# Input projection products split into two column halves of TensorE in a decoder trunk step

## The edit

Each product of a projection tile is issued as two products of 64 stationary columns. The first writes partitions 0 to 63 of the PSUM bank, the second 64 to 127; both read the same moving operand `xT[:, k, :]`. The semaphores stay on the second of the two.

```diff
-                    w = ring[:, n % RING, (k % 2) * 512 + j * P:(k % 2) * 512 + (j + 1) * P]
-                    last = mm(ps[:, bank, 0:NT], w, xT[:, k, :], start=k == 0, stop=k == KT - 1)
+                    c0 = (k % 2) * 512 + j * P
+                    for lo in (0, 64):
+                        last = mm(ps[lo:lo + 64, bank, 0:NT], ring[:, n % RING, c0 + lo:c0 + lo + 64], xT[:, k, :],
+                                  start=k == 0, stop=k == KT - 1)
```

## The program it belongs to

```python
proj = jnp.einsum('btd,dn->btn', x, w_in_l).astype(f32)      # x: 288 x 1024, w_in: 1024 x 3592
qa, ka, va, oa, ia, fa, qb, fb, ib, gb = jnp.split(proj, SPLIT_POINTS, axis=-1)
...                                                          # mLSTM and HGRN2 scans, chunkwise
x = _layernorm(ALPHA * x + concat(h_a, h_b) @ w_out_l)
ffn = moe(x)                                                 # 32 experts: gate, up, down, each 1024 x 1024
```

## The kernel as it stood

| what | value |
|---|---|
| time, median of 3 runs | 1200.2 us (1200.02 to 1201.63) |
| span of the profiled execution | 1199.7 us |
| TensorE busy | 1128.7 us, 94% |
| VectorE / ScalarE / GpSimd busy | 401.0 / 208.3 / 57.2 us |
| chain that ended last, by engine | PE 62%, DMA 26%, DVE 7% |
| chain, largest lines | L1240 39%, expert weight transfers 25%, L734 6%, L1125 3%, L1007 2% |
| L734 products, 128x288, 448 records | 117.7 us busy, mean 420 ns |
| L734 weight loads, 128x128, 448 records | 86.1 us busy, mean 196 ns |
| DMA rate, 40 slices of 30 us | 70 to 318 GB/s in the first 180 us, about 428 from 300 us on |

### Profiler output for the unedited kernel

How to read it: one execution, slowest core, us unless ns; L and a number is a source line. 1 busy time by engine, 2 the same in 40 slices (tenths; PEclk the granted TensorE clock), 3 DMA queues, 4 the chain that set the end, 5 groups by cost and what they waited for, 6 DMA issues and landing times.

```text
span 1199.7 us, 13344 instructions
## 1 busy us (share of the span) xinstructions
PE 1128.7 (94%) x5741; PEld 476.1 (40%) x5756; DVE 401.0 (33%) x626; ACT 208.3 (17%) x390; POOL 57.2 (5%) x69
## 2 busy tenths in 40 slices
PE   6899999999999999999999999999999999999996
PEld 5677775644333332333333333333333333232331
DVE  6976445642222123222222222222222322212213
ACT  4345332511010110010101010101010101020011
POOL 2200241200000000000000000000000000000000
PEclk9999999999999999999999999999999999999998
DMA  9652227699999999999999999999999999999994
GB/s 318 209 178 70 71 75 249 273 361 414 428 429 428 428 429 428 428 428 429 413 430 428 429 426 430 427 429 426 428 423 430 421 430 426 428 428 428 411 423 155
DMA packets 44636, 442.20 MB, mean 369 GB/s; under 512 B 5104, under 2 KB 5536, under 8 KB 18464
## 3 DMA queue, kind: packets, MB, share of 16 engines
q1 hardware_dynamic: 39712, 425.67, 85.0%
q0 software_dynamic: 4864, 15.64, 4.1%
HBM read 436.56 MB, written 4.73 MB: 368 GB/s over the span
## 4 chain that ended last, share of the span: by engine, by line
PE 62%; DMA 26%; DVE 7%; issue 1%; ACT 1%; SPq 1%; POOL 1%; DVEq 0%
PE ps L1240 39%; DMA four<-in_w_up 20%; PE ps L734 6%; DMA four<-in_w_gate 5%; PE ps L1125 3%; PE ps L1007 2%; DVE y_s L2271 2%; PE ps L1180 1%; PE ps L1216 1%; PE ps L762 1%; PE ps L1283 1%; DVE h_s L2267 1%; DMA V<-in_p_sample 1%; PE ps L1129 1%; PE ps L1234 1%
## 5 line engine op out<-in xcount | busy, mean ns | idle before, releaser
L1240 PE MATMUL ps<-ring,hTe 128*64 128x512 f32 x688 | 207.0, 599 | 5.1 <-issue 5.1
L1240 PE MATMUL ps<-four,xTe 128*64 128x512 f32 x608 | 181.4, 611 | 10.2 <-DMA four<-in_w_up 10.2
L1240 PE MATMUL ps<-ring,xTe 128*64 128x512 f32 x400 | 128.9, 598 | 1.4 <-DMA four<-in_w_gate 1.4
L734 PE MATMUL ps<-xT,ring 128*128 128x288 f32 x448 | 117.7, 420 | 5.0 <-ACT rows L1447 2.4
L1240 PE MATMUL ps<-four,xTe1b 128*64 128x512 f32 x352 | 112.5, 600 | 8.7 <-DMA four<-in_w_up 8.7
L1240 PEld LDWEIGHTS ps<-ring,hTe 128*64 128x64 f32 x688 | 59.1, 136 | 122.5 <-issue 122.0
L1240 PE MATMUL ps<-four,hTe 128*64 128x512 f32 x256 | 106.6, 599 | 0.0
L734 PEld LDWEIGHTS ps<-xT,ring 128*128 128x128 f32 x448 | 86.1, 196 | 31.2 <-issue 3.0
L2267 DVE TENSOR_SCALAR h_s<-ps 128x512 f32<-128x512 f32 x32 | 21.8, 683 | 193.5 <-PE ps L1240 193.5
L1240 PEld LDWEIGHTS ps<-four,xTe 128*64 128x64 f32 x608 | 51.2, 139 | 79.6 <-issue 79.4
L2239 DVE TENSOR_TENSOR xs<-xs,ps 128x512 f32<-128x512 f32 x56 | 38.5, 687 | 117.6 <-PE ps L1216 117.6
(11 more groups left out here) (446 smaller groups left out, 1087.5 us busy)
## 6 DMA issues: line engine op xcount, KB each, us to landing
four<-in_w_gate SPq DMA_DIRECT2D x44, 2048.0 KB, 17.6
ring<-in_w_down SPq DMA_DIRECT2D x41, 2048.0 KB, 15.8
four<-in_w_up SPq DMA_DIRECT2D x33, 2048.0 KB, 15.9
ring<-in_w_up SPq DMA_DIRECT2D x31, 2048.0 KB, 15.1
ring<-in_w_gate SPq DMA_DIRECT2D x18, 2048.0 KB, 12.6
four<-in_w_down SPq DMA_DIRECT2D x13, 2048.0 KB, 18.0
ring<-in_w_in SPq DMA_DIRECT2D x28, 512.0 KB, 5.7
ring<-in_w_down SPq DMA_DIRECT2D x10, 1024.0 KB, 16.3
```

What stands on the lines that cost most here:

```text
L734: last = mm(ps[:, bank, 0:NT], w, xT[:, k, :], start=k == 0, stop=k == KT - 1)
L1240: last = mm(ps[64 * q:64 * q + 64, bank0 + half, :], lhs(k, q), weights(stage, k, q)[:, half * 512:(half + 1) * 512], start=w == 2 and k = ...
```

## Timing with the edit

Run time stayed within half a per cent, up by 0.21%.

The changed kernel takes 1202.22 us (median of 20 runs) beside 1200.17 us for the kernel before on the same chip: ratio 1.0021, 95% interval 1.0014 to 1.0029. The medians lie 2.05 us apart; the ratio itself stands for 2.5 us, its interval for 1.7 to 3.5. The profiled execution has a span of 1201.9 us (1199.7 before).

A forecast was written before the change was run, and what follows sets the result against it. TensorE was taken to bound the mixer and DMA the expert stage behind it. About 18 projection tiles on the chain at 0.2 us each add 3.6 us, giving 1203.8 us, range 1200.0 to 1208.0.

The forecast's parts named there:

- Inside a tile nothing.: Inside a projection tile: doubled records cost nothing, as the two 64-column halves run side by side at 0.84 ns per column.
- 0.10 us is lost at a change to full width: Expert stage: the last pair stands 0.53 us ahead of the full-width product, where 0.43 is its pace.
- 0.27 for two changes: Mixer's small levels: of 0.82 us, full products take 0.50 and tiled streaming some 0.05, leaving 0.27 for two changes.
- 0.2 us a tile, 18 tiles, 3.6 us.: Mixer's chain of waits: about 18 projection tiles, each losing 0.2 us at changes of form, 3.6 us added.
- the upper value: Projection tiles on the mixer's chain: 18 at 0.27 us each, 4.9 us at most.
- A delay of the mixer reaches the end undiminished.: Expert stage behind the mixer: it streams weights at the DMA limit once buffers go, so the mixer's whole delay remains.
- The other side: Projection tiles: halves start early and hide loads, returning 0.04 us a boundary; about 1199 us or no change; faster 0.07.

## Looking back

### Why the prediction was right, and where its sum was too large

The prediction was slower by 3.6 us, 1203.8 us; the change made the kernel slower by 2.05 us, 1202.22 us, ratio 1.0021 (1.0014 to 1.0029), which stands for 2.5 us.

The mechanism is the predicted one, but the nearness of the two numbers is partly luck: the price of a change was taken a little too low and the number of new changes too high, and the two errors offset each other in part.

**The main cause.** TensorE loses time at each change between full-width products and column tiles, and the change put such changes around the projection tiles, which on the chain stand between full-width products. With full width on both sides a tile costs 0.30 us more: 0.10 ahead of it, 0.15 in its own start to start (3.88 to 4.03 us), 0.05 behind the first record after it (0.10 where products and not transposes follow, so 0.35 in all). Over the whole mixer that makes 2.50 us, once the differences of the granted clock are taken off. The proof is in two runs. When the level products between the tiles were split into halves as well, so that no full-width level stood beside a split tile any more, the kernel with split projection took 1199.77 us beside 1199.17 for the kernel before (ratio 1.0003, 0.9993 to 1.0013); with the levels split, splitting the projection took nothing that can be measured (1200.07 without it). And when only every other product of a tile was split, so that changes multiplied while fewer products were split, it took 1233.12 us beside 1199.21. Split only in the tiles behind TensorE's wait at 59 us, the kernel had the whole cost (ratio 1.0024).

**"Inside a tile nothing."** Right. The product stream is busy for 117.5 us with 896 records, 117.7 with 448, and two tiles in a row grow by 0.15 us together, as one does. Splitting into four quarters, four times the records, gave 1.0014 (1.0004 to 1.0024), not three times the cost.

**"0.10 us is lost at a change to full width" (from the expert stage) and "0.27 for two changes" (from the mixer's small levels).** Both sizes held, the second a little low. With every other product of a tile split, a pair of changes costs 0.35 us against the uniform pace of 0.2425 us a record: about 0.10 ahead of each new form, then 0.11 us behind the first full-width record and 0.05 behind the first halves. The weight loads explain the second part as far as the trace shows it: those of a new form do not run behind the old form's last records, but start with the form itself, after some 0.4 us of an idle load path, so the first load is not hidden. The Trainium skill, "TensorEngine Tiling (Array Packing)", Key Properties, says that a change of tiling mode, not only of the tile, drains TensorE. The trace is in line with that: at each change the load path stands idle for some 0.4 us, and the new form starts 0.34 us behind the last start of the old one, where 0.24 is the pace; whether the array is quite empty by then, no trace here shows. The Trainium skill, "TensorE: Matmul & The Clock Gate", LDWEIGHTS, puts a load at its columns over 1.2 in ns, 107 ns for 128 and 53 for 64. With every other product split the trace agrees, with 0.11 and 0.05 us left uncovered, but where a split tile is followed by transposes, their first load is of 128 columns too and leaves only 0.05 us uncovered.

**"0.2 us a tile, 18 tiles, 3.6 us."** This is the mis-sized term. From 59 us to the output projection the lag grows to 2.44 us (2.50 without the lower clock), 0.14 for each of 18 tiles. At 0.30 to 0.35 us a pair that is 7 or 8 new pairs of changes, where 3.6 us at 0.27 stood for 13. Fewer of the changes were new than I took: two tiles in a row share one pair, beside 32-column products a change of width stood there before, and one wait for VectorE gave 0.33 us back. I had allowed for tiled neighbours and waits with a quarter off the upper value; half was due.

**"A delay of the mixer reaches the end undiminished."** Nearly so: 2.44 us at 185 us, 2.48 at 225 us, 2.2 at the end of the profiled executions, whose clock fell at different times behind the mixer. The better evidence is in the six kernels whose mixer was measured against the kernel before: their timed ratios rise with the delay of the mixer, from 0.9996 at 0.03 us to 1.0021 and 1.0024 at 2.50 and 2.49. The first eight tiles are outside of this: split alone they gave 0.9996 (0.9986 to 1.0006), since TensorE then waits for ScalarE's rows until 59.06 us, as it does until 59.07 in the kernel before.

**The other side, halves that start without waiting for the array, hide their shorter loads and give 0.04 us at each tile's boundary back.** It did not occur. There was no such 0.04 us: it is what the pace of 0.2425 us, rounded to 0.24, leaves over sixteen records, and two full-width tiles in a row take 7.76 us, twice 3.88. And nothing was hidden: the first pair of halves behind a change is followed after 0.29 us, not 0.24. A shorter load leaves less uncovered than a full one (0.05 against 0.11), but only where the change itself is already paid.

What stays open is how the 0.10 us ahead of a new form divides into the array's running empty and the issue of the first load; no run separated them.

### What to carry to other kernels

Look at a TensorE stretch as a row of forms (128, 64 or 32 columns) and count where the form changes: in these fp32 products each change cost 0.15 to 0.20 us, and the products inside a uniform stretch nothing, whether split in two or four. A product of full width gains nothing from being issued in column halves, and if its neighbours stay full it pays; where halves are wanted, give the neighbours the same form. A table of how far the same instruction lags in one trace behind the other finds such a cost of 0.2% place by place, where one execution's span would not.

### What the runs showed of the hardware that I had not expected

A change between 64 and 32 columns costs as one to or from full width does: behind the same 32-column products a tile takes 4.08 us on the chain at full width, 4.03 as 64-column halves and 3.88 as 32-column quarters.

The granted clock falls at different times in different executions, and one fall costs nearly as much (1.7 us) as the change studied. The stretch from 55 to 65 us, kernel before and then the kernel with early tiles split, whose tile at 59 us is the same (busy us of each engine, granted clock, DMA share, GB/s):

```profile
55.00:65.00 10.00, 7.56 (x26) 5.35 (x25) 9.42 (x13) 3.89 (x7) 2.62 (x5) 0.83 1.03 238
```

```profile
55.00:65.00 10.00, 8.02 (x40) 6.09 (x39) 9.46 (x12) 4.25 (x8) 3.16 (x5) 1.00 1.04 225
```

At 0.83 the tile behind the wait took 5.84 us, at 1.00 it took 4.15. A mean of 0.83 over 10 us is 3.4 us at the lower level of 1.2 GHz and the rest at 2.4, which loses 1.7 us, as the tile shows. In both executions TensorE had stood idle for about 2 us and more just before. Such dips are in the executions of any of these kernels, so spans of single profiles differ by several us (1195.6 to 1202.1 among kernels whose medians lie within 3 us); what compared well was the chain with those excesses taken off.
